# Block inversion in a hybrid decoder step: products, mask and update on half of the columns

### Which function is being tuned?

```python
a_mat = jnp.where(strict, jnp.einsum('...id,...jd->...ij', kbeta, kc) * decay, 0.0)
eye = jnp.eye(C, dtype=jnp.float32)
t_mat = lax.linalg.triangular_solve(eye + a_mat, jnp.broadcast_to(eye, a_mat.shape), left_side=True, lower=True)
u = t_mat @ (vc * bch[..., None])
w = t_mat @ (kbeta * jnp.exp(gcum)[..., None])
```

### What was edited?

A level changes only the columns of its blocks' first halves (`tm`) or second halves (`tt`). The products now take only those 64 of 128 columns as the moving operand and write them packed; the mask constants are stored packed; VectorE masks 64 columns per head and scatters them into `ys`. Since `ys` is also a full 128-column weight operand, it is zeroed once per layer by GpSimd, and after each level a memset clears the quarter that the next level doesn't overwrite.

```diff
--- before.py
+++ after.py
@@ -91,7 +91,7 @@
                      & (i[None, :] % (2 * b) < b))
     put("level1T", low(1).T)
     for b in LEVELS:
-        put(f"level{b}", low(b))
+        put(f"level{b}", low(b)[:, i % (2 * b) < b])
     put("head_rows", np.repeat(np.eye(4), P, 1))
     freq = 500000.0 ** (-np.arange(8, dtype=np.float32) / np.float32(8))
     ang = (np.arange(L, dtype=np.float32)[:, None] * freq.astype(np.float32)[None]).astype(np.float32)
@@ -142,7 +142,7 @@
     "slot_ones": 2, "slot_zero": 4, "so": 1, "so_mm": 2, "sq": 48, "ss": 6, "ss_acc": 6, "st": 1, "state_in": 288, "stored": 288,
     "tm_act": 2, "tok_act": 14, "tok_dve": 7, "tt0": 1, "tt_turned": 2, "turned": 21, "up_taken": 44, "v_in0": 704, "v_in1": 704,
     "v_n": 1, "v_new": 1, "v_own": 1, "vn": 2, "vn_mm": 2, "w_hi0": 94, "w_hi1": 94, "w_lo0": 94, "w_lo1": 94, "w_raw0": 752, "w_raw1": 752,
-    "x_new": 24, "y_copied": 24, "y_mm0": 6, "y_mm1": 6, "ys0": 6, "ys1": 6, "z_mm0": 6, "z_mm1": 6,
+    "x_new": 24, "ys_zero": 1, "y_copied": 24, "y_mm0": 6, "y_mm1": 6, "ys0": 6, "ys1": 6, "z_mm0": 6, "z_mm1": 6,
 }
 
 
@@ -879,6 +879,8 @@
                         pool.wait_ge(S("slot_zero"), V("slot_zero", i + 1))
                     for s in range(2):
                         pool.wait_ge(S(f"mm_done{s}"), V(f"mm_done{s}", M0["wo"]))
+                    pool.memset(ys[:, :, :], 0.0).then_inc(S("ys_zero"), 1)
+                    pool.wait_ge(S("ys_zero"), V("ys_zero", 1))
                     for i in range(2):
                         if i:
                             pool.wait_ge(S("slot_ones"), V("slot_ones", i))
@@ -1388,17 +1390,23 @@
                     for k, b in enumerate(LEVELS):
                         for t in range(NT):
                             dve.wait_ge(S(f"y_mm{t}"), V(f"y_mm{t}", k + 1))
-                            m = C(f"level{b}").unsqueeze(1).broadcast_to([P, H, P])
-                            tt2(h4(ys[:, t, :]), h4(ps[:, 3 * t, :]), m, ALU.mult).then_inc(S(f"ys{t}"), 1)
+                            if k == 0 and t == 0:
+                                dve.wait_ge(S("ys_zero"), V("ys_zero", 1))
+                            m = C(f"level{b}").rearrange("p (c e) -> p c e", e=b).unsqueeze(1).broadcast_to([P, H, P // (2 * b), b])
+                            tt2(ys[:, t, :].rearrange("p (h c a e) -> p h c a e", h=H, a=2, e=b)[:, :, :, 0, :],
+                                ps[:, 3 * t, 0:2 * P].rearrange("p (h c e) -> p h c e", h=H, e=b), m, ALU.mult).then_inc(S(f"ys{t}"), 1)
                         if k in (1, 5):
                             sample_top(2 if k == 1 else 3)
                         for t in range(NT):
                             dve.wait_ge(S(f"z_mm{t}"), V(f"z_mm{t}", k + 1))
                             dve.wait_ge(S("tm_act"), V("tm_act", 2))
                             part = lambda ap, side: ap.rearrange("p (c a e) -> p c a e", a=2, e=b)[:, :, side, :]
+                            flat2 = lambda bank: ps[:, bank, 0:2 * P].rearrange("p (c e) -> p c e", e=b)
                             if k < len(LEVELS) - 1:
-                                tt2(part(tm[:, t, :], 0), part(tm[:, t, :], 0), part(ps[:, 3 * t + 1, :], 0), ALU.subtract)
-                            tt2(part(tt[:, t, :], 1), part(tt[:, t, :], 1), part(ps[:, 3 * t + 2, :], 1), ALU.subtract).then_inc(S(f"lev{t}"), 1)
+                                tt2(part(tm[:, t, :], 0), part(tm[:, t, :], 0), flat2(3 * t + 1), ALU.subtract)
+                            tt2(part(tt[:, t, :], 1), part(tt[:, t, :], 1), flat2(3 * t + 2), ALU.subtract).then_inc(S(f"lev{t}"), 1)
+                            if k < len(LEVELS) - 1:
+                                dve.memset(ys[:, t, :].rearrange("p (c q e) -> p c q e", q=4, e=b)[:, :, 2, :], 0.0)
                         for step in between.get(k, []):
                             step()
 
@@ -1808,6 +1816,14 @@
                                 ins = mm(ps[0:B, bank, (1 - m) * GW:(2 - m) * GW], C("to_token", OROWS)[:, c * B:(c + 1) * B], oms[:, j, :], start=(j == pairs[0]), stop=(j == pairs[-1]))
                         ins.then_inc(S("so_mm"), 1)
 
+                    def half(ap, side, k):
+
+                        return ap.rearrange("p (c a e) -> p c a e", a=2, e=LEVELS[k])[:, :, side, :]
+
+                    def packed(bank, h, k):
+
+                        return ps[:, bank, h * (P // 2):(h + 1) * (P // 2)].rearrange("p (c e) -> p c e", e=LEVELS[k])
+
                     for k in range(len(LEVELS)):
                         for t in range(NT):
                             if k == 0:
@@ -1819,7 +1835,7 @@
                                 pe.wait_ge(S(f"lev{t}"), V(f"lev{t}", k))
                             for h in range(H):
                                 hs = slice(h * P, (h + 1) * P)
-                                ins = mm(ps[:, 3 * t, hs], at_[:, t, hs], tm[:, t, hs], start=True, stop=True)
+                                ins = mm(packed(3 * t, h, k), at_[:, t, hs], half(tm[:, t, hs], 0, k), start=True, stop=True)
                             ins.then_inc(S(f"y_mm{t}"), 1)
                         if k == 2:
                             state_mm(0)
@@ -1835,8 +1851,8 @@
                             for h in range(H):
                                 hs = slice(h * P, (h + 1) * P)
                                 if k < len(LEVELS) - 1:
-                                    mm(ps[:, 3 * t + 1, hs], tt[:, t, hs], ys[:, t, hs], start=True, stop=True)
-                                ins = mm(ps[:, 3 * t + 2, hs], ys[:, t, hs], tt[:, t, hs], start=True, stop=True)
+                                    mm(packed(3 * t + 1, h, k), tt[:, t, hs], half(ys[:, t, hs], 0, k), start=True, stop=True)
+                                ins = mm(packed(3 * t + 2, h, k), ys[:, t, hs], half(tt[:, t, hs], 1, k), start=True, stop=True)
                             ins.then_inc(S(f"z_mm{t}"), 1)
                         if k in (1, 5):
                             spread_max(2 if k == 1 else 3)
```

### What does the profiler show before the change?

The page is one execution under the profiler, slowest core; times in us unless marked ns, Lnnn a source line. Parts: engine busy times, 40 slices in busy tenths (PEclk is TensorE's granted clock), DMA queues, the critical chain, the costliest instruction groups (busy, mean ns, idle before and its releaser), DMA issues.

```text
span 1513.2 us, 27870 instructions
## 1 busy us (share of the span) xinstructions
PE 1314.4 (87%) x9864; PEld 1221.0 (81%) x9864; DVE 914.7 (60%) x1524; ACT 617.1 (41%) x1151; POOL 233.3 (15%) x238
## 2 busy tenths in 40 slices
PE   6999998995568779999989999799845888799997
PEld 5999988974456579999989999799623757699996
DVE  4676346567675557664476664654776565666544
ACT  4665354324120345443556644533420204544443
POOL 2000011006264020000110000200264521100000
PEclk9999998985578699999989999899765878999998
DMA  6565564553464235555646646544465424365553
GB/s 224 168 194 174 152 177 136 157 163 109 144 187 130 87 111 173 188 161 154 192 139 189 186 148 166 176 146 133 125 190 153 145 84 139 106 188 179 159 164 94
DMA packets 286119, 234.15 MB, mean 155 GB/s; under 512 B 19898, under 2 KB 282018, under 8 KB 286056
## 3 DMA queue, kind: packets, MB, share of 16 engines
q1 hardware_dynamic: 286056, 233.37, 50.3%
HBM read 228.65 MB, written 5.37 MB: 155 GB/s over the span
## 4 chain that ended last, share of the span: by engine, by line
PE 70%; DVE 16%; issue 6%; ACT 3%; DMA 2%; POOL 2%; SPq 0%; DVEq 0%; POOLq 0%; ACTq 0%
PE ps L1503 19%; PE ps L1504 19%; PE ps L1505 19%; DVE wlo L956 3%; PE ps L1731 2%; PE ps L1839 2%; PE ps L1838 2%; DVE nlo L1003 2%; DVE s L1203 1%; POOL kslot L934 1%; ACT whi L597 1%; DVE yt L986 1%; PE ps L1621 1%; DMA raw<-in_w_in_dram 1%; PE ps L1822 1%
## 5 line engine op out<-in xcount | busy, mean ns | idle before, releaser
L1503 PE MATMUL ps<-nhi,whi 128*128 128x264 f32 x1936 | 562.3, 290 | 44.8 <-DVE nlo L1003 34.4
L956 DVE TENSOR_TENSOR wlo<-raw,whi 128x1024 fp32r<-128x1024 f32 (+2 forms) x376 | 394.7, 1091 | 277.5 <-ACT whi L597 277.1
L1504 PE MATMUL ps<-nlo,whi 128*128 128x264 f32 x1936 | 556.3, 287 | 0.0
L1505 PE MATMUL ps<-nhi,wlo 128*128 128x264 f32 x1936 | 555.7, 287 | 0.0
L1503 PEld LDWEIGHTS ps<-nhi,whi 128*128 128x128 f32 x1936 | 372.9, 193 | 52.1 <-DVE nlo L1003 27.6
L597 ACT ACTIVATE whi<-raw 128x1024 fp32r<-128x1024 f32 (+2 forms) x376 | 336.8, 945 | 173.7 <-PE ps L1505 112.7
L1504 PEld LDWEIGHTS ps<-nlo,whi 128*128 128x128 f32 x1936 | 373.2, 193 | 0.2
L1505 PEld LDWEIGHTS ps<-nhi,wlo 128*128 128x128 f32 x1936 | 370.9, 192 | 0.0
L1503 PE MATMUL ps<-hhi,whi 128*128 128x264 f32 x704 | 204.1, 290 | 9.3 <-DVE hlo L973 9.1
L1505 PE MATMUL ps<-hhi,wlo 128*128 128x264 f32 x704 | 202.8, 288 | 0.0
L1504 PE MATMUL ps<-hlo,whi 128*128 128x264 f32 x704 | 202.4, 287 | 0.0
(11 more groups left out here) (343 smaller groups left out, 1432.5 us busy)
## 6 DMA issues: line engine op xcount, KB each, us to landing
raw<-in_ffn_gate_dram SPq DMA_DIRECT2D x44, 1024.0 KB, 5.3
raw<-in_ffn_up_dram SPq DMA_DIRECT2D x44, 1024.0 KB, 5.3
raw<-in_ffn_down_dram SPq DMA_DIRECT2D x64, 704.0 KB, 4.6
raw<-in_w_in_dram SPq DMA_DIRECT2D x24, 1024.0 KB, 5.7
kslot<-in_cache_fox_k_dram SPq DMA_DIRECT2D x128, 128.0 KB, 2.7
vslot<-in_cache_fox_v_dram SPq DMA_DIRECT2D x128, 128.0 KB, 2.5
raw<-in_w_out_dram SPq DMA_DIRECT2D x8, 1024.0 KB, 5.1
kslot<-in_state_swa_k_dram SPq DMA_DIRECT2D x32, 128.0 KB, 2.7
```

The costliest lines, as they stand in the source:

```text
L956: tt2(wlo[s][:, a:b], raw[s][:, a:b], whi[s][:, a:b].bitcast(F32), ALU.subtract).then_inc(S(f"w_lo{s}"), 1)
L1503: mm(out, wh, hi_, start=first, stop=False)
L1504: mm(out, wh, lo_, start=False, stop=False)
L1505: return mm(out, wl, hi_, start=False, stop=last)
```

### How long did it take before?

| | |
|---|---|
| time, median of 3 | 1516.01 us (1514.52 to 1517.2) |
| span of the profiled execution | 1513.2 us |
| PE / VectorE / ScalarE / GpSimd busy | 87% / 60% / 41% / 15% |
| the levels of the first layer | from 427.6 to 486 us of the span |
| the levels of the second layer | end at 1230 us of the span |

### Faster or slower?

The kernel now needs 2.0% more time.

The changed kernel takes 1545.88 us (median of 4, 1543.81 to 1547.5) against 1516.07 us: 1.0197 times the time of before, 95% interval 1.0182 to 1.0211, so about 30 us slower. Its profiled execution has a span of 1543.4 us against 1513.2 us.

A forecast was written before the change was run, and what follows sets the result against it. The prediction took each inversion level as a loop between TensorE and VectorE: TensorE unchanged, masks saving 1.6 us and memsets losing 0.8 us per layer, net 0.8 to 1.5, about 2 us in all: 1514.0 us, range 1508 to 1521.

The forecast's parts named there:

- A product of 64 columns costs what one of 128 costs: Inversion levels on TensorE: 64 and 128 moving columns run at the same rate, each product seeming to cost its weight load.
- On TensorE I expect nothing: Products y and z of the inversion levels: halving their moving columns from 128 to 64 per head changes no TensorE time.
- The named way to the other side: Levels' products: TensorE stays longer at the lower clock, 5 us lost per layer, 1524 us; all slower outcomes together 0.22.
- the count: Levels' products at the lower clock: some 50 more slow ones per layer, at 0.213 instead of 0.11 us each.
- VectorE's part: Masks and memsets of the levels: 1.6 us saved and 0.8 us lost per layer; net of all 0.8 to 1.5 us.
- The mask operation: VectorE in each level: halved, it should fall from 684 ns to the 416 ns of an update.
- a memset: VectorE, behind each update but the last level's: 128 columns, 0.15 to 0.25 us; 0.8 us lost per layer.
- the mask of the first tile: VectorE in the levels: only this tile's mask lies on the path, 6 levels x 0.27 = 1.6 us saved per layer.

### Why was the prediction wrong?

**The outcome and its cause.** The forecast was 1514 us, about 2 us faster; the kernel took 1545.88 us, 30 us slower. The main cause is TensorE's clock: with 64 instead of 128 moving columns per product the granted clock over the levels fell from 0.84 to 0.61, and the levels of each layer took 71.9 instead of 58.7 us. It was shown three ways. With the products back on 128 columns and the rest of the change kept, the kernel took 1512.17 us, with a clock of 0.84 and 0.87 over the two layers' levels. With nothing but the halving, on plain contiguous columns in the kernel before (half of each result is left out, so the inverse isn't computed), it took 1543.47 us at a clock of 0.61. With the same 64 columns streamed twice, 1513.07 us at 0.87 and 0.86.

**A product of 64 columns costs what one of 128 costs: right.** The prediction read that from other products in the trace, and the kernel after confirms it: two instructions in 0.22 us at the full clock and in 0.43 us at the lower one, with either width. So the halving had next to nothing to give: the one level that ran at the full clock in both kernels became 0.2 us shorter. That the load of the 128-column weights sets this pace was not tested. One row fits it: at the full clock, eight instructions with 64 moving columns took 0.45 us with weights of 64 columns and 1.08 us with weights of 128. The Trainium skill ("TensorE: Matmul & The Clock Gate", section "LDWEIGHTS (loading the stationary operand)") gives a weight load, in ns, as its number of columns divided by 1.2, which makes an estimate of 107 ns for 128 columns. That agrees with the 0.11 us per instruction at the full clock, while at the lower clock the trace shows 0.213 us.

**"On TensorE I expect nothing": this is the step that failed.** From an unchanged time per instruction it concluded an unchanged TensorE, and took the kernel's clock as given. But an instruction that takes as long at a given clock can still change which clock is granted. From 444.40 to 462.60 us of the changed kernel TensorE was busy for the whole 18.20 us, and the granted clock stayed at 0.50; in the kernel before, with 128-column products, it rose to full speed 5.2 us after the first product of the levels. The clock has two values here, 1.0 and 0.5, so a mean of 0.84 over 58.7 us means 19 us at the lower one, and 0.61 over 71.9 us means 56 us. The Trainium skill ("TensorE: Matmul & The Clock Gate", section "What's actually happening") says that a hardware block sets the clock "based on how busy the PE has been recently". Taken as the busy time of the profile, the traces don't agree with it: in the changed kernel TensorE was busy for 64.6 of the 71.9 us of the first layer's levels at a clock of 0.61, and in the kernel before for 48.8 of 58.7 us at 0.84.

**The named way to the other side was the true one, and mis-sized.** The prediction named a way in which the kernel would get slower: with half the columns streaming TensorE stays longer at the lower clock, some 50 more instructions per layer run slowly, and this costs 5 us per layer, 1524 us in all. It gave all slower outcomes together a chance of 0.22, and its range ended at 1521 us, below that figure. The way cost 13 us per layer. The step that was too small is the count. Of the 272 instructions of a layer's levels some 66 ran at the lower clock before and 192 after, so some 126 more, and at 0.10 us each that is 13 us. Left out were also the products of the sample tokens that lie in between: in the first layer 28 of their instructions took 3.58 instead of 1.91 us, and twelve of 256 columns 5.29 instead of 2.76 us. These 4 us were in part made up for, as TensorE's idle time in the levels shrank from 9.9 to 7.3 us.

Another 3.2 us were lost behind the second layer's levels. The clock was at full speed at the end of these levels in both kernels and fell soon after; it stayed at 0.50 for 20 us in the changed kernel (1258.1 to 1278.3 us) and for 10 us in the kernel before (1235.0 to 1245.1 us). With the plain halving nothing was lost there (282.6 against 282.8 us), so why it stayed low for longer in the changed kernel is open.

**VectorE's part: a gain of the forecast's size is possible, but not for all of its reasons.** The forecast was a gain of 2 us. With the full products and the new VectorE work the kernel was 0.2% faster than before (ratio 0.998, 0.9965 to 0.9995), 1 to 5 us. With the same VectorE work and the 64 columns streamed twice no gain stood out (ratio 0.9996, 0.9982 to 1.0009). The mask operation fell from 684 to 419 ns as forecast, and a memset took 0.165 us against a forecast of 0.15 to 0.25. But the mask of the first tile was not on the path in all six levels: in the first level the second tile's y products cover it, and the y and z products run on without a gap in both kernels. In the trace of the kernel with full products the levels were 0.2 us shorter in one layer and 1.0 us in the other, part of which is where the clock happened to rise; the rest of the 3 us isn't assigned.

### What carries over to other kernels?

Here 64 instead of 128 moving columns per fp32 product saved almost nothing beside weights of 128 columns, and they took the clock from everything around them: half the streaming work made the kernel 2% slower, and streaming a useless second copy brought the time back. Before narrowing a moving operand, read two things in the trace: the start-to-start time of a narrow product with the same weights, and the granted clock of the stretch. An engine without gaps doesn't secure that clock, as the 18.20 us at 0.50 show. If neither improves, keep the full width and take the cut only on the engine that reads the result.

### What was not expected of the hardware?

A TensorE that was busy 18.20 of 18.20 us stayed at the lower level of its clock (granted 0.50, 1.2 GHz) as long as its fp32 products had 64 moving columns beside 128-column weights, in both layers and also with plain contiguous operands. Behind 257-column products the clock came to full speed, and the 64-column products that followed without a pause, from 469.18 to 476.7 us, kept it; after the idle time that came next it was low again. Whether a longer run of narrow products would lose the full clock by itself wasn't tried. Moving operands interleaved in pieces of 2 to 64 columns showed hardly any cost of their own: streamed twice, pairs of them started 0.23 us apart in the first level, with pieces of 2, and 0.22 us apart in the later ones, where whole columns had 0.22 us. Each product wrote its result contiguously in all these kernels, so nothing is shown of interleaved output.
